# Half a gate product placed ahead of each expert's down product, and the delta rule's state products placed ahead of the first rise

### Which function is being tuned?

```python
def gdn_chunked(q, k, v, g, beta, s0):       # once for each of two directions
    ...
    t_inv = lax.linalg.triangular_solve(eye + a_mat, ...)   # eye + a_mat is unit lower triangular
    u = t_inv @ (vc * bc[..., None])
    w = t_inv @ (kb * jnp.exp(gcum)[..., None])
    ...
    def step(state, xs):
        q_i, k_i, u_i, w_i, a_i, gl_i = xs
        v_new = u_i - w_i @ state
        o_i = q_i @ state + a_i @ v_new
        state = state * jnp.exp(gl_i)[..., None, None] + jnp.swapaxes(k_i, -1, -2) @ v_new
        return state, o_i

def expert_choice_ffn(h, w_router, b_router, w_gate, w_up, w_down):
    ...
    gate, idx = lax.top_k(jnp.swapaxes(aff, 1, 2), cap)      # 128 rows for each of 16 experts
    xe = jax.vmap(lambda hb, ib: hb[ib])(h, idx)
    hid = silu(einsum("becd,edf->becf", xe, w_gate)) * einsum("becd,edf->becf", xe, w_up)
    ye = einsum("becf,efd->becd", hid, w_down) * gate[..., None]
    return ...   # ye is added to the rows that idx names
```

### What was edited?

The half of the next expert's gate product (its first two weight tiles of four) stands between the turning of the gated rows and the down product; the other half comes after the down product. The first expert's gate product is cut in two as well, with nothing between. In the delta rule, the state products of the previous tile stand directly after the turning of `A`, ahead of the first rise (and not behind it). No engine but TensorE has its list changed.

```diff
@@ delta_pe
         if ready:
             for d in range(2):
                 turn(u, d)
+            if u:
+                for d in range(2):
+                    state(past, d)
 ...
         for n in range(1, RISE):
             for d in range(2):
                 once(u, d, n)
-            if u and n == 1:
-                for d in range(2):
-                    state(past, d)
@@ experts_pe
-    def product(i, m, lhs, b0):
-        for u in range(NU):
+    def product(i, m, lhs, b0, slices=range(NU)):
+        for u in slices:
 ...
-    T.wait_ge(*s.at("xe_in", 0))
-    turn8(k.xe, "xe_turned", 0, (None, None))
-    for i in range(NE):
+    def gate(i, slices):
         T.wait_ge(*s.at("xeT_made", i, 1))
         if i:
             T.wait_ge(*s.at("hid_gated", i - 1, 1))
-        product(i, 0, k.xeT, 0)
+        product(i, 0, k.xeT, 0, slices)
+
+    T.wait_ge(*s.at("xe_in", 0))
+    turn8(k.xe, "xe_turned", 0, (None, None))
+    gate(0, range(NU // 2))
+    for i in range(NE):
+        gate(i, range(NU // 2, NU))
         if i:
             T.wait_ge(*s.at("hid_made", i - 1, 1))
         product(i, 1, k.xeT, 2)
@@
         T.wait_ge(*s.at("hid_made", i, 1))
         turn8(k.hid, "hid_turned", i, [("xeT_made", i + 1, g) for g in range(2)])
+        if i + 1 < NE:
+            gate(i + 1, range(NU // 2))
         T.wait_ge(*s.at("hidT_made", i, 1))
```

### Where does the old version spend its time?

How to read it: one execution, slowest core, us unless ns; L and a number is a source line. 1 busy time by engine, 2 the same in 40 slices (tenths; PEclk the granted TensorE clock), 3 DMA queues, 4 the chain that set the end, 5 groups by cost and what they waited for, 6 DMA issues and landing times. The chain is left out here.

```text
span 4912.8 us, 46759 instructions
## 1 busy us (share of the span) xinstructions
PE 4607.5 (94%) x18765; PEld 2363.4 (48%) x18765; DVE 1681.1 (34%) x3054; ACT 1029.2 (21%) x1809; POOL 515.0 (10%) x523
## 2 busy tenths in 40 slices
PE   9999999899999999899999999889899996999996
PEld 4444444344454444444444443444688843444443
DVE  4333200344554444436554001442167624000001
ACT  2000000244444444200000001322322313000001
POOL 0000000033222222200000001000043300000000
PEclk9999999999999999999999999999899998999998
DMA  3111211111111110022222210121111105888885
GB/s 130 43 43 43 84 39 32 46 38 39 41 32 42 34 36 18 30 86 86 86 86 86 98 39 23 48 64 47 56 48 60 54 17 210 296 304 315 297 303 204
DMA packets 335222, 452.19 MB, mean 92 GB/s; under 512 B 61616, under 2 KB 263070, under 8 KB 334496
## 3 DMA queue, kind: packets, MB, share of 16 engines
q1 hardware_dynamic: 328944, 427.18, 26.0%
q0 software_dynamic: 4752, 17.30, 1.5%
q10 hardware_dynamic: 1312, 4.72, 0.2%
HBM read 403.00 MB, written 41.95 MB: 91 GB/s over the span
## 5 line engine op out<-in xcount | busy, mean ns | idle before, releaser
L1018 PE MATMUL bank<-hT,ring 128*128 128x512 f32 x1536 | 688.7, 603 | 25.2 <-ACT mix_r L1101 14.5
L532 PE MATMUL bank<-ffn_hidden,ring 128*128 128x512 f32 x1408 | 613.7, 595 | 2.7 <-DVE ffn_hidden L606 2.7
L509 PE MATMUL bank<-xT,ring 128*128 128x512 f32 x1280 | 562.4, 592 | 0.0
L1018 PEld LDWEIGHTS bank<-hT,ring 128*128 128x128 f32 x1536 | 291.0, 194 | 385.8 <-issue 341.5
L532 PEld LDWEIGHTS bank<-ffn_hidden,ring 128*128 128x128 f32 x1408 | 268.8, 191 | 340.7 <-issue 337.1
L509 PE MATMUL bank<-hT,ring 128*128 128x512 f32 x960 | 430.1, 594 | 0.0
L509 PEld LDWEIGHTS bank<-xT,ring 128*128 128x128 f32 x1280 | 243.4, 190 | 305.9 <-issue 294.7
L509 PEld LDWEIGHTS bank<-hT,ring 128*128 128x128 f32 x960 | 181.0, 190 | 219.9 <-issue 219.9
L2809 PE MATMUL bank<-more,hidT 128*128 128x512 f32 x512 | 224.0, 596 | 12.7 <-ACT hidT L2839 12.7
L313 ACT ACTIVATE squares<-xT 128x512 f32<-128x512 f32 x64 | 40.3, 629 | 884.7 <-DVE xT L675 657.3
L2809 PE MATMUL bank<-ring,xeT 128*128 128x512 f32 x512 | 224.9, 598 | 0.7 <-ACT xeT L2839 0.7
(11 more groups left out here) (427 smaller groups left out, 5746.1 us busy)
## 6 DMA issues: line engine op xcount, KB each, us to landing
ring<-in_w_gate SPq DMA_DIRECT2D x64, 1024.0 KB, 7.1
more<-in_w_up SPq DMA_DIRECT2D x64, 1024.0 KB, 5.3
more<-in_w_down SPq DMA_DIRECT2D x64, 1024.0 KB, 4.9
ring<-in_w_ffn_gu SPq DMA_DIRECT2D x44, 1024.0 KB, 5.2
ring<-in_w_in SPq DMA_DIRECT2D x76, 512.0 KB, 3.9
ring<-in_w_mod SPq DMA_DIRECT2D x24, 1024.0 KB, 5.6
ring<-in_w_ffn_down SPq DMA_DIRECT2D x16, 1024.0 KB, 4.9
x_kept<-xT SPq DMA_DIRECT2D x2, 4096.0 KB
```

What stands on the lines that cost most here:

```text
L509: last = T.matmul(banks[BANK_OF_PRODUCT[m]][:, :], rows[:, a, :], tokens[:, a, :], start=a == 0, stop=a == HK - 1)
L532: last = T.matmul(k.bank[n][:, :], tile[:, a, c * P:(c + 1) * P], hidden[:, c0 + a, h * HALF:(h + 1) * HALF], start=c0 + a == 0, stop=c0 + ...
L1018: last = T.matmul(b[:, :], tile[:, a, :], k.hT[:, a, h * HALF:(h + 1) * HALF], start=a == 0, stop=a == KC - 1)
```

### How fast was the old version?

| what | value |
|---|---|
| time, median of 3 runs | 4916.95 us (4910.97 to 4917.11) |
| profiled execution, its own time | 4914.03 us |
| its span in the trace | 4912.8 us |
| TensorE busy | 4607.5 us (94%) |
| VectorE, ScalarE, GpSimd busy | 1681.1, 1029.2, 515.0 us |
| granted TensorE clock, mean | 0.977 |

### Did it help?

The kernel now needs 0.65% less time.

| | before | after |
|---|---|---|
| median | 4916.95 us (4910.97 to 4917.11, 4 runs) | 4883.76 us (4882.31 to 4884.57, 4 runs) |
| profiled execution, its own time | 4914.03 us | 4882.31 us |
| its span in the trace | 4912.8 us | 4881.1 us |
| TensorE busy | 4607.5 us | 4598.7 us |
| granted TensorE clock, mean | 0.977 | 0.977 |

The ratio of after to before is 0.9935, with a 95% interval of 0.9918 to 0.9952. The kernel is 33.2 us faster by the medians and 31.7 us by the two spans; the forecast was 25 us. TensorE's busy time fell by 8.8 us although its work is the same, which hints that more than idle time was saved.

The account below looks back on a forecast made before the run. The prediction took TensorE to bound both places, with only its idle gaps to be won. From 4916.95 us it took off 12 us for the experts and 13 us for the delta rule: 4892 us, range 4885 to 4905.

Parts of the forecast that it names:

- What bounds the kernel: Delta rule and expert stage: TensorE bounds both, so only its idle gaps can be won; neither edit adds or removes arithmetic.
- The experts' term: Expert stage, down product: half a gate product covers the 0.80 us copy of turned rows for 15 experts, 12 us.
- the weight tiles: Expert stage: gate tiles are wanted earlier, but TensorE waits for no weight now and their slots are free.
- The delta rule's term: State products fill the first rise's wait; second direction's doubling then waits for XT; about 1.5 us a step, 13 us in nine.
- nothing later in the step would swallow anything: Rest of a delta step: no slack swallows the gain; TensorE shows no gap beyond 0.3 us to the next step.
- The strongest way to the other side: Expert stage: late first gate tiles cost about 1.5 us an expert, 22 us in all, eating the delta rule's gain: 4926 us.

### Why was the prediction right in direction and too small in size?

**The main cause of the measured 33.2 us is that the change fills two repeated waits of TensorE with work that was there anyway: the 0.80 us before each expert's down product and the 1.66 us before the first rise of each delta step. That is worth more than the waits as listed.** With only the half gate product moved the kernel took 4896.84 us, 17.8 us less than the kernel before beside it (4914.62 us); with only the state products moved it took 4897.01 us, 17.6 us less. In the two traces, whose spans differ by 31.7 us, 14.6 us lie in the expert stage and 17.0 us in the delta rule. Two steps of the prediction failed: the price of the experts' wait was taken too small, and the clock was left out.

**What bounds the kernel: right.** The prediction said that TensorE bounds both places and only its idle gaps can be won. The down product's wait for ScalarE went from 12.7 us to 0.8 us, and the first rise's waits for GpSimd from 18.5 us to 3.2 us.

**The experts' term, 15 x 0.80 = 12 us: mis-sized.** The prediction covered the 0.80 us wait of the down product in fifteen experts. This is one step that failed. The 0.80 us is the idle time that the trace lists between the end it gives for the turning of the gated rows and the first matmul behind it. What the wait costs is read from start to start: the next product started 1.89 us after the turning's start and now starts 0.93 us after it, and the down product behind the wait took 14.00 us and takes 13.90. From expert to expert it was 44.73 us and became 43.67 us: 1.06 us, 15.9 us for fifteen experts. With only one weight tile of the gate product moved (4894.02 us) the stage showed these 15.9 us in full, so the gain hangs on the copy being hidden and not on how much is put in front of it.

**What half a product gives back: not seen ahead.** The prediction looked at the weight tiles, and they came in time, with TensorE waiting for none. The wait that did appear was another, for the gathered rows of the next expert. The half product is taken out of the time in which one expert's rows are added and the next ones are gathered (27.5 us before, 20.6 us after), and in that time the adding became slower (6.1 to 6.9 us before, 10.2 to 11.5 us after), most likely since the loads of the next gate tiles now start just before it and not behind it; no run tested that. In two experts TensorE waits for the rows, 0.66 and 0.42 us, and their stretches are 0.8 and 0.5 us longer than the others. That leaves 14.6 of the 15.9 us. With only one weight tile ahead 24 us are left for the chain, and TensorE waited for no rows.

**The delta rule's term, 13 us of waits: about right and a little high.** The prediction moved the two state products into the 1.66 us wait before the first rise and took 1.5 us a step, from the second direction's doubling that would have to wait for VectorE's `XT`. The trace shows 0.49 us of that very wait, 1.44 us won by the next level's rise and 1.33 us over a whole steady step. The prediction held that nothing later in the step would swallow anything; the rises' waits for VectorE's `X` grew from 1.6 to 3.2 us over the nine steps. The 17.0 us of the stage come to about 11.8 us of waits when what follows is taken off, close to 9 x 1.33 = 12 us.

**The clock: left out, the other step that failed.** In the kernel before, the granted clock fell to 1.2 GHz behind the first rise's 1.66 us wait in three of nine steps. Such a fall cost about 1.6 us where nothing absorbed it, and 0.6 us in the one step where a later wait was shorter for it: about 3.8 us. The state products that the prediction moved were the very rows that ran slowly in those steps; it read one undisturbed step and multiplied. In the kernel after the clock does not fall in the stage's nine later steps. With only one of the two state products moved (4900.91 us) 0.77 us of the wait was left, and the clock did not fall in that trace either. Over six traces, one for each kernel, it fell in 7 of 27 steps with the long wait, each time right behind it, and in 0 of 27 without it, so in these traces the falls hang on the long wait. The Trainium skill, page "TensorE: Matmul & The Clock Gate", section "What's actually happening", says that the clock is gated by how busy the engine has recently been; the traces agree in that every fall stands right behind the longest repeated wait of the stage. The Trainium skill's section "A second HAM failure mode: psum-queue depth-cycling" on the same page tells of short idle times between groups of matmuls that make the clock swing between its two levels; that is the nearest case to this one, though it is told for bf16 and for a kernel that cycles through PSUM banks. What the rows do not settle is why the clock falls in one step and not in the next, which has the same waits.

**Short stops.** Beside waits and clock TensorE stops for 0.3 to 1.9 us in the middle of a level with nothing in the profile that it waits for: 3.3 us in all in the nine steps before, 1.9 us after, 0 to 2.0 us in the other kernels. As listed that makes 1.4 us of the 17.0. Their cause is open; no run was made on it. 11.8 + 3.8 + 1.4 = 17.0 us, where the split is good to about 1 us: a wait that follows a stop can absorb part of it (the step with the stop of 1.9 us took 34.33 us, and 33.31 us in a trace of the same order without a stop), and the 11.8 us are what is left.

**The strongest way to the other side did not happen.** The prediction gave it as DMA engines that deliver the first gate tiles too late for their earlier place, 1.5 us an expert. The gate tiles' median time from issue to landing did go from 7.1 us to 12.2 us, but no product waited for one.

In the sum, 25 us were forecast where the traces have 31.7: the waits as such came to about 26.4 us (14.6 + 11.8), with the experts' part above and the delta rule's below what was said, and the clock and the short stops add about 5.2 us. That the waits alone come near the forecast 25 us is in part luck, since the two errors in them have opposite signs. The time of 4883.76 us fell 1.24 us outside of the range.

### What carries over to other kernels?

Read the price of a repeated wait from start to start of the rows on both sides (here 1.06 us), since the listed idle time (0.80 us) leaves out that work which waits for nothing starts earlier than the listed end, and that the first product behind the wait took longer. Where a wait of a microsecond or two repeats on TensorE, look at every instance and not at one: some of them may be followed by a stretch at the lower clock, and filling the wait wins that as well. The filler needs only to be as long as the wait; here a quarter of the product did as much as half in the run times (4894.02 and 4896.84 us, whose spreads overlap) and 1.4 us more in the traces, since it left more time to the chain of adding and gathering rows that starts behind the down product.

### What did the runs show of the hardware that was not expected?

- The clock fell behind waits as short as 1.66 us (followed by 0.25 us) in an engine that was busy for 316 of 342 us of the stage, in 7 of 27 steps. A fall cost up to 1.6 us. Behind waits of 0.77 us or less it did not fall, in 27 steps.
- The same indirect transfer of 128 rows of 4 KB that adds to memory took 6.1 to 6.9 us from its issue to the next VectorE row with no gate product placed ahead of the down product, 9.9 to 10.8 us with a quarter of it and 10.2 to 11.5 us with half of it. In the slow cases the 1 MB loads of the gate tiles started 1.3 us ahead of it; in the last instance of the kernel after, with no such load, it took 6.1 us. That the loads are the cause was not tested.
